# Expert stage of a decoder layer: products with a block's rounded weights first, then those with its rests

### Which function is being tuned?

```python
def peer_ffn(x, wq, subkeys, u, v):
    ...
    eidx = jnp.take_along_axis(cidx.reshape(n, PEER_HEADS, PEER_TOPK * PEER_TOPK), ci, axis=-1)
    gate = jax.nn.softmax(cs.astype(jnp.float32), axis=-1).astype(x.dtype)
    ...
    def chunk(args):
        xc, ec, gc = args
        hid = jax.nn.gelu(jnp.einsum('cd,chkd->chk', xc, u[ec]))
        return jnp.einsum('chk,chkd->cd', gc * hid, v[ec])
```

### What was edited?

In `u_split_block` the 16 products with `hi` come first, then the 16 with `lo`. In `v_block` the 12 products with `hi` come first, then the 8 with `lo`; the last block of all keeps an order by banks. ScalarE rounds a block of 128x2048 in one operation and VectorE subtracts it in one. A rounded buffer is free once the products with `hi` of the block two before are done (`hi_used`) and its subtraction is done; a `lo` buffer, and a `wm` buffer, once the whole block two before is done. The second kept bank at the end of the first half is announced by its last product (`bank_kept`). The waits of the loads on SyncE count one operation per block instead of two.

```diff
--- before.py
+++ after.py
@@ -449,7 +450,7 @@
                     if half == 0 and mv < RAW:
                         load_after_block(a["v"][:, mv, :], m_v(0) - RAW + mv + 1, s)
                     else:
-                        load_after_v(a["v"][:, mv + HALF * half, :], 2 * (mv + 2 * HALF * half - RAW + 1), s)
+                        load_after_v(a["v"][:, mv + HALF * half, :], mv + 2 * HALF * half - RAW + 1, s)
 
                 def load_gates(q, g):
                     sp.dma_start(gs[:, g, 0:TD * GROUP_J], gate_dram[q].rearrange("i t j -> i (t j)")).then_inc(gate_loaded[g], 16)
...
@@ -841,16 +842,16 @@
                 else:
                     pe.wait_ge(u_summed, r - 1)
                 acc_bank = bank[s % 2]
+                pe.wait_ge(v_hi_ready, r + (HALF + 1))
                 for k in range(KT):
-                    if k % 8 == 0:
-                        pe.wait_ge(v_hi_ready, 2 * r + (2 * HALF + k // 8 + 1))
-                        pe.wait_ge(v_lo_ready, 2 * r + (2 * HALF + k // 8 + 1))
                     w = slice(k * P, (k + 1) * P)
-                    mm(acc_bank[:, 0:2 * TD], hi[:, s % 2, w], xr[:, k, :], start=(k == 0), stop=False, skip_group_check=True)
+                    last = mm(acc_bank[:, 0:2 * TD], hi[:, s % 2, w], xr[:, k, :], start=(k == 0), stop=False, skip_group_check=True)
+                last.then_inc(hi_used, 1)
+                pe.wait_ge(v_lo_ready, r + (HALF + 1))
+                for k in range(KT):
+                    w = slice(k * P, (k + 1) * P)
                     last = mm(acc_bank[:, 0:REST_COLS], lo[:, s % 2, w], xr[:, k, 0:REST_COLS], start=False, stop=(k == KT - 1),
                               skip_group_check=True)
-                    if k == 7:
-                        last.then_inc(v_half_done, 1)
                 last.then_inc(block_done, 1)
 
             pe.wait_ge(xn_ready, KT)
...
@@ -933,48 +934,62 @@
                     w, vh, vl = wm[:, s % 2, :], hi[:, s % 2, :], lo[:, s % 2, :]
                     whole, packed, rest = w[:, 0:P], w[:, P:2 * P], w[:, 2 * P:3 * P]
 
-                    def split_loaded(part):
-                        pe.wait_ge(v_hi_ready, 2 * mv + (4 * HALF * half + 1 + part))
-                        pe.wait_ge(v_lo_ready, 2 * mv + (4 * HALF * half + 1 + part))
-
-                    def second_tile(dc):
+                    def rounded_ready():
+                        pe.wait_ge(v_hi_ready, mv + (2 * HALF * half + 1))
+
+                    def rest_ready():
+                        pe.wait_ge(v_lo_ready, mv + (2 * HALF * half + 1))
+
+                    def rounded_second(dc):
                         cols = slice(dc * 512, (dc + 1) * 512)
                         mm(bank[4 + dc][:, :], packed, vh[:, cols], start=opening and half == 0, stop=False, skip_group_check=True)
+
+                    def rest_second(dc):
+                        cols = slice(dc * 512, (dc + 1) * 512)
                         return mm(bank[4 + dc][0:TS, :], packed[:, 0:TS], vl[:, cols], start=False, stop=closing, skip_group_check=True)
 
-                    def first_tile(dc):
+                    def rounded_first(dc):
                         cols = slice(dc * 512, (dc + 1) * 512)
-                        mm(bank[dc][:, :], whole, vl[:, cols], start=opening and (half == 0 or dc < 2), stop=False, skip_group_check=True)
-                        mm(bank[dc][:, :], whole, vh[:, cols], start=False, stop=False, skip_group_check=True)
-                        return mm(bank[dc][:, :], rest, vh[:, cols], start=False, stop=closing, skip_group_check=True)
-
+                        mm(bank[dc][:, :], whole, vh[:, cols], start=opening and (half == 0 or dc < 2), stop=False, skip_group_check=True)
+                        return mm(bank[dc][:, :], rest, vh[:, cols], start=False, stop=False, skip_group_check=True)
+
+                    def rest_first(dc):
+                        cols = slice(dc * 512, (dc + 1) * 512)
+                        return mm(bank[dc][:, :], whole, vl[:, cols], start=False, stop=closing, skip_group_check=True)
+
+                    rounded_ready()
                     if closing and half:
+                        rest_ready()
                         for dc in range(4):
-                            if dc % 2 == 0:
-                                split_loaded(dc // 2)
-                            second_tile(dc).then_inc(sums_done, 1)
+                            rounded_second(dc)
+                            rest_second(dc).then_inc(sums_done, 1)
                         for dc in range(4):
-                            last = first_tile(dc)
+                            rounded_first(dc)
+                            last = rest_first(dc)
                             if dc < 3:
                                 last.then_inc(sums_done, 1)
                             if dc == 1:
                                 fold_second_tiles()
                     else:
-                        for part in range(2):
-                            split_loaded(part)
-                            for dc in (2 * part, 2 * part + 1):
-                                second_tile(dc)
-                            if opening and part == 0:
-                                if half:
-                                    pe.wait_ge(u_summed, HALF)
-                                else:
-                                    pe.wait_ge(acc_evacuated, M_PEER + HALF)
-                            for dc in (2 * part, 2 * part + 1):
-                                last = first_tile(dc)
-                                if closing and dc == 0:
-                                    last.then_inc(sums_done, 1)
-                            if part == 0:
-                                last.then_inc(v_half_done, 1)
+                        for dc in range(4):
+                            rounded_second(dc)
+                        if opening:
+                            if half:
+                                pe.wait_ge(u_summed, HALF)
+                            else:
+                                pe.wait_ge(acc_evacuated, M_PEER + HALF)
+                        for dc in range(4):
+                            last = rounded_first(dc)
+                        last.then_inc(hi_used, 1)
+                        rest_ready()
+                        for dc in range(4):
+                            rest_second(dc)
+                        for dc in range(4):
+                            last = rest_first(dc)
+                            if closing and dc == 0:
+                                last.then_inc(sums_done, 1)
+                            if closing and dc == 1:
+                                last.then_inc(bank_kept, 1)
                     last.then_inc(block_done, 1)
 
                 def fold_second_tiles():
...
@@ -1242,13 +1257,12 @@
 
                 s, m = n % RAW, SPLIT_0 + n
                 ac.wait_ge(raw_loaded[s], 16 * ((m + 8) // RAW + 1))
-                for part in range(2):
-                    if part == 0 and n >= 2:
-                        ac.wait_ge(v_half_done, n - 1)
-                    else:
-                        ac.wait_ge(block_done, m - 1)
-                    cols = slice(part * 1024, (part + 1) * 1024)
-                    do(hi[:, s % 2, cols], raw[:, s, cols], ACT.Copy).then_inc(v_hi_ready, 1)
+                if n >= 2:
+                    ac.wait_ge(hi_used, n - 1)
+                    ac.wait_ge(v_lo_ready, n - 1)
+                else:
+                    ac.wait_ge(block_done, M_WQ + KT)
+                do(hi[:, s % 2, :], raw[:, s, :], ACT.Copy).then_inc(v_hi_ready, 1)
 
             def spread_xn(k):
 
...
@@ -1278,6 +1292,8 @@
                 if half or mv >= GATED_EARLY:
                     ac.wait_ge(gated, mv + (HALF * half + 1) - GATED_EARLY)
                     weights = wmt[:, (mv % 2) * TD:(mv % 2 + 1) * TD]
+                if half or mv >= 2:
+                    ac.wait_ge(block_done, SPLIT_0 + 2 * HALF * half + mv - 1)
                 do(wm[:, mv % 2, 0:TD], weights, ACT.Copy).then_inc(wm_hi, 1)
 
             for r in range(1, HALF):
...
@@ -1328,7 +1344,7 @@
                         if x == 0:
                             ac.wait_ge(sums_done, 1)
                         else:
-                            ac.wait_ge(v_half_done, HALF)
+                            ac.wait_ge(bank_kept, 1)
                         do(kept[x], bank[x][:, :], ACT.Copy).then_inc(half_kept, 1)
 
             def square(src, x):
...
@@ -1814,12 +1830,12 @@
             apply_gates(BATCHES - 1)
             items_to(items_by(HALF - 1))
 
-            def rest_split(n, part):
-
-                cols = slice(part * 1024, (part + 1) * 1024)
-                dv.wait_ge(v_hi_ready, 2 * n + part + 1)
-                vec.tensor_tensor(lo[:, n % 2, cols], raw[:, n % RAW, cols], hi[:, n % 2, cols].bitcast(F32),
-                                  ALU.subtract).then_inc(v_lo_ready, 1)
+            def rest_split(n):
+
```

(15 more changed lines are left out.)

### What does the profiler show before the change?

One profiled execution on the slowest core, in us unless ns is written; L12 is line 12 of the kernel. 1 busy time (PEld: TensorE's weight loads), 2 busy tenths in 40 slices (PEclk: granted clock), 3 DMA queues, 4 the chain that ended last, 5 costly groups with the idle time before them and its releaser, 6 DMA issues.

```text
span 1825.8 us, 29669 instructions
## 1 busy us (share of the span) xinstructions
PE 1796.2 (98%) x11530; PEld 1639.8 (90%) x11530; DVE 1390.8 (76%) x2166; ACT 762.5 (42%) x1039; POOL 165.6 (9%) x155
## 2 busy tenths in 40 slices
PE   7999999998999999999999999999999999999997
PEld 7999999998999999999987777779999998777775
DVE  5546667566539696888457889889999998998986
ACT  5233445544322101111135555555555555554554
POOL 0000000000000112122200000011111111010100
PEclk9999999999999999999999999999999999999999
DMA  8874543455543798898899999999999999999984
GB/s 282 280 299 140 164 139 137 186 172 196 185 161 139 282 351 303 320 332 334 334 395 354 326 323 330 347 339 371 374 366 378 376 366 340 360 345 367 363 310 150
DMA packets 77074, 530.07 MB, mean 290 GB/s; under 512 B 9251, under 2 KB 9668, under 8 KB 16188
## 3 DMA queue, kind: packets, MB, share of 16 engines
q1 hardware_dynamic: 53792, 377.73, 55.9%
q0 software_dynamic: 22528, 150.55, 23.1%
q10 hardware_dynamic: 668, 0.65, 0.1%
HBM read 512.06 MB, written 15.20 MB: 289 GB/s over the span
## 4 chain that ended last, share of the span: by engine, by line
PE 97%; DVE 1%; DMA 1%; issue 1%; ACT 0%; SPq 0%; DVEq 0%; ACTq 0%
PE bank L833 18%; PE bank L849 11%; PE bank L565 8%; PE bank L567 8%; PE bank L566 8%; PE bank L943 6%; PE bank L942 6%; PE bank L947 6%; PE bank L948 6%; PE bank L949 6%; PE bank L850 5%; PE bank L908 2%; DMA raw<-in_w_in 1%; PE bank L651 0%; PE bank L867 0%
## 5 line engine op out<-in xcount | busy, mean ns | idle before, releaser
L1821 DVE TENSOR_TENSOR lo<-raw,hi 128x1024 fp32r<-128x1024 f32 x384 | 463.8, 1221 | 110.9 <-ACT hi L1251 110.4
L1251 ACT ACTIVATE hi<-raw 128x1024 fp32r<-128x1024 f32 x384 | 404.8, 1059 | 325.8 <-PE bank L949 236.1
L833 PE MATMUL bank<-hT,raw 128*128 128x192 f32 x2048 | 337.6, 326 | 0.0
L833 PEld LDWEIGHTS bank<-hT,raw 128*128 128x128 f32 x2048 | 332.2, 190 | 0.3 <-issue 0.3
L849 PE MATMUL bank<-xr,hi 128*128 128x384 f32 x1024 | 291.3, 359 | 0.0
L565 PE MATMUL bank<-act,hi 128*128 128x256 f32 x960 | 279.3, 291 | 11.4 <-issue 6.9
L566 PE MATMUL bank<-act,hi 128*128 128x256 f32 x960 | 272.8, 284 | 0.0
L567 PE MATMUL bank<-act,lo 128*128 128x256 f32 x960 | 272.8, 284 | 0.0
L850 PE MATMUL bank<-xr,lo 128*128 128x192 f32 x1024 | 256.3, 250 | 0.0
L1363 DVE TENSOR_TENSOR lo<-raw,hi 128x2048 fp32r<-128x2048 f32 x76 | 174.1, 2291 | 106.3 <-ACT hi L1027 71.0
L943 PE MATMUL bank<-lo,wm 128*64 128x512 f32 x512 | 202.8, 396 | 0.0
(11 more groups left out here) (276 smaller groups left out, 2214.0 us busy)
## 6 DMA issues: line engine op xcount, KB each, us to landing
raw<-in_u SPq DMA_DIRECT2D x128, 1024.0 KB
raw<-in_v SPq DMA_DIRECT2D x128, 1024.0 KB
raw<-in_w_in SPq DMA_DIRECT2D x44, 1024.0 KB
raw<-in_w_out SPq DMA_DIRECT2D x16, 1024.0 KB
raw<-in_wq SPq DMA_DIRECT2D x16, 1024.0 KB
gate_matrix<-gs POOLq DMA_DIRECT2D x12, 768.0 KB, 11.2
gs<-gate_matrix SPq DMA_DIRECT2D x12, 768.0 KB, 9.5
raw<-in_cmp_w SPq DMA_DIRECT2D x8, 1024.0 KB
```

What stands on the lines that cost most here:

```text
L833: last = mm(bank[s % 2][:, 0:TD], raw[:, s, k * P:(k + 1) * P], xn[:, k, 0:TD], start=(k == 0), stop=(k == KT - 1))
L1251: do(hi[:, s % 2, cols], raw[:, s, cols], ACT.Copy).then_inc(v_hi_ready, 1)
L1821: vec.tensor_tensor(lo[:, n % 2, cols], raw[:, n % RAW, cols], hi[:, n % 2, cols].bitcast(F32), ALU.subtract).then_inc(v_lo_ready, 1)
```

### How long did it take before?

| what | value |
|---|---|
| time, median of 3 (lowest to highest) | 1825.76 us (1825.58 to 1827.28) |
| time of the profiled execution, and its span | 1827.58 us, 1825.8 us |
| granted TensorE clock, mean | 0.997 |
| TensorE busy | 1796.2 us (98%) |
| VectorE busy | 1390.8 us (76%) |
| ScalarE busy | 762.5 us (42%) |
| DMA | 530.07 MB, mean 290 GB/s |
| chain of waits by engine | PE 97%, DVE 1%, DMA 1%, issue 1% |
| subtraction of half a block (L1821), 128x1024, x384 | 1221 ns each |
| subtraction of a whole block in an earlier stage (L1363), 128x2048, x76 | 2291 ns each |
| rounding of half a block (L1251), 128x1024, x384 | 1059 ns each |

### What was expected?

TensorE was taken to set the end, at 97% of the chain of waits. Relief of at most 0.5 us and an unchanged pace of products summed to 0 us: 1,825 us, range 1,807 to 1,835.

### Faster or slower?

The kernel needs nearly the same time, 0.37% more.

The changed kernel took 1833.18 us (median of 6 runs, 1832.43 to 1835.33) against 1825.99 us (6 runs, 1825.54 to 1827.28) of the kernel before, taken beside it: 7.2 us more, ratio 1.0037 with a 95% interval of 1.0027 to 1.0047. The profiled execution took 1832.98 us, with a span of 1830.8 us and a granted TensorE clock of 0.998.

A forecast was written before the change was run, and what follows sets the result against it.

The forecast's parts named there:

- the side I had thought least likely: Whole kernel: a slower time, given a chance of 0.24, against 0.40 for the same and 0.36 for faster.
- The new waits leave room: Split blocks: subtraction may start once the block two before is done, ends 2.3 us later; rests wanted some 7 us after start.
- the stall of 0.5 us: TensorE from 950 to 1,810 us: all it lost to another engine, so the most that relieving the others could give.
- The relief: VectorE: one subtraction of about 2.29 us replaces two of 1.22 us, 0.15 us less on each of 192 blocks.
- The pace of the products in a `u` block: Second half's u blocks: 175 ns plus 110 ns in runs equals the old pair of 284 ns, so 0 us.
- The way to a gain of 17 us: Second half's u blocks: if alternation costs 17 ns a pair, 64 x 16 pairs give back 17 us: 1,808 us.
- the way to 1,836 us: Second half's u blocks, strongest way to slower: short products in a run take 120 ns, 10 ns more on 1,024.
- another order keeps 229 ns a product: v blocks: all 20 products have 512 columns, 4.57 us a block, and another order should keep that pace.
- The handover: Between the halves: first kept bank complete three products before the end instead of halfway, which may add some tenths.

### Why the prediction of no change was wrong

I had forecast 1,825 us, no change, with 1,807 to 1,835 us as the range. The time, 1833.2 us, lies in the range, on the side I had thought least likely.

The main cause of the 7.2 us is that a whole-block rounding holds VectorE's subtraction up longer just where ScalarE comes late. In the two v parts (two of the expert layer's four stretches, each of 64 blocks of the table `v`) ScalarE stands now and then for 2 to 5 us at an operation that needs VectorE (mostly 4.6 us, at the GELU of the gathered pairs' dot products), and the next rounding stands behind it in the program. When it then rounds the next block, VectorE must wait 1.93 us for the whole block instead of 1.08 us for a half before it can subtract, and the rests of the gates (`wm`), which TensorE needs at the next block's start, come behind the subtraction. At seven of the 128 v blocks, where TensorE had stalled by at most 0.7 us, it now stalls by 0.8 to 1.4 us (six of the seven behind the GELU, one where ScalarE waits for `xr`), some 5 us more in all, and the parts grew by 3.0 us in the first v part and 2.0 us in the second. With the halves put back alone the kernel took 1828.2 us, and with the whole-block operations kept and that GELU moved behind the next rounding it took 1826.3 us. Another 1.4 to 1.5 us is a slower pace of the products in the second `u` part.

Point by point:

- The step that failed was "The new waits leave room": that a whole-block subtraction may start when the block two before is done and so always ends in time for TensorE. I had worked out the slack of a block whose rounding is on time: a subtraction begins when the block two before is done, ends 2.3 us later, and the gates' rests, 0.5 us behind it, keep 1.8 us. That holds for most of the 128 v blocks, and only seven of them carry the cost. I never asked when the rounding itself can begin. My sum had no term for ScalarE at all, and averages hid it: ScalarE is busy 42% of the span, yet the wait at the same GELU stands just ahead of the stall of 0.5 us that I quoted as the most TensorE had to lose. Read from the starts of the products, TensorE already lost 2.3 us at the starts of v blocks before the change, and moving that GELU in the kernel before takes 1.8 us away (1824.8 us). With the change that loss is 7.4 us, 5.1 us more.
- The relief was real and worth nothing, as forecast: 24.7 us less of VectorE's time in subtractions (463.8 to 439.1 us), no gain for TensorE.
- The pace of the products in a `u` block, where the change runs sixteen products of 384 columns and then sixteen of 192 in place of pairs, was right in its mechanism and was put at no cost. I had read 175 ns for a 384-column product in a run and 110 ns for a 192-column one, the latter set by its weight load; measured were 176 and 110 ns. The sum missed by 1 to 2 ns a pair: 4.57 us a block instead of 4.55 us, 1.4 us over 64 blocks, where I had put 0. The way to a gain of 17 us, in which alternation would have cost 17 ns a pair, did not come about, nor did the way to 1,836 us (just above the range that I gave) by 120 ns a short product. The Trainium skill, in "TensorE: Matmul & The Clock Gate", section "LDWEIGHTS (loading the stationary operand)", gives a weight load as its columns divided by 1.2, in ns; an estimate by it is 107 ns for 128 columns, and the trace's 110 ns agrees.
- In the v blocks another order keeps 229 ns a product, as forecast: the medians of the distances between the starts of its twenty products add up to 4.57 us a block after and 4.58 us before.
- The handover from the last v block of the first half to the first `u` block of the second took 0.16 us more (0.39 us from start to start instead of 0.23 us), near the "some tenths" of the forecast.

The Trainium skill, in "Perfetto Trace Analysis", section "Optimizing Scalar/DVE Operations", has both sides of this trade: grouping into larger operations helps an engine that is saturated, and "If Scalar/Vector aren't saturated, but are causing bubbles on other engines, breaking up instructions may allow work to be completed sooner." The traces agree with the second: VectorE was 75% busy over the span and 83% from 960 to 1,180 us, and halves are 5.0 us faster than whole blocks in the new order.

What stays open: the traces hold 6.4 of the 7.2 us, and the kernel with the halves put back is 2.0 us over the kernel before by its times but 0.6 us by its three parts. The rest is of the size by which single executions differ, and was not placed. Why a run of sixteen is 1 to 2 ns a pair slower than the alternating pairs was not tried either.

### What carries over to other kernels?

When two operations of a half become one of the whole, the work gets shorter but the handoff to the next engine comes later by about half its length (0.85 us of 1.93 us here); that is free only where the chain starts on time. So look for the places where the first engine of the chain is late, that is, where it waits in order for another engine just ahead of it, and count the slack there and not in the usual block. A short row of waits on the bounding engine is not proof of slack, it is where the slack has already run out; and moving the late engine's wait behind the urgent work (6.9 us here, but only 1.8 us in the kernel before) can be worth more than the size of the operations (5.0 us).

### What did the runs show of the hardware?

The issue of a gather on GpSimd waits for the end of the VectorE operation that runs beside it. The 64 issues of `v` rows took 1116 ns each before and 1936 ns in the changed kernel, where 79 of the 128 issues of both tables overlap a 128x2048 subtraction of two SBUF operands; 23 of these last 3.0 us and 29 last 2.7 us. One of the latter beside VectorE's timeline in the changed kernel:

```profile
1249.44 2.71 POOL L531 DMA_INDIRECT rows_sb<-in_u_rows,pairs  x1 [6.44 <-DVE acc L1712]
...
1249.06 2.28 DVE L1838 TENSOR_TENSOR lo<-raw,hi 128x2048 fp32r<-128x2048 f32 x1
```

It ends 0.81 us after the subtraction does. From 900 us on, all 75 issues of the changed kernel that start at least 0.05 us into a subtraction, a dot product or a weighted sum of VectorE, and over 0.13 us ahead of its end, end 0.81 or 0.82 us after it; in the kernel before all 47 such issues end 0.81 to 0.83 us after. So the issue is longer because the operation that it meets is longer. The Trainium skill, in "SBUF — State Buffer", section "Who interferes with whom", says that a VectorE instruction with two SBUF inputs contends with a GpSimd instruction that reads SBUF; the trace agrees, as the issue reads its row numbers (`pairs`) there. No cost of it shows here: VectorE's idle time ahead of its two operations on gathered rows was 30.3 us before and 31.5 us after.

The clock fell behind a long wait of TensorE. In the kernel with whole blocks in the old order TensorE stood 2.61 us at 1,057 us; the mean granted clock was 1.00 from 1,053 to 1,057 us and 0.57 from 1,057 to 1,061 us, and the 512-column products behind the stall started 427 ns apart (1.2 GHz) instead of 229 ns (2.4 GHz) for 3.4 us, until the clock rose:

```profile
1053.00:1057.00 4.00, 1.53 (x7) 0.94 (x5) 2.85 (x5) 3.99 (x6) 0.00 (x0) 1.00 0.84 320
1057.00:1061.00 4.00, 3.85 (x10) 2.85 (x11) 2.85 (x5) 0.05 (x1) 0.00 (x0) 0.57 0.81 283
```

These are the windows of that kernel: busy time of PE, PEld, DVE, ACT and POOL, then the granted clock, the share of DMA and GB/s. In the changed kernel, with its stalls of about 1 us, the granted clock stayed at 1.00 from 960 to 1,180 us and from 1,540 to 1,800 us.
